# bf16 copies of reloaded projection weights, 64 columns of ones in the first two attentions, and a third attention one slot later

**Profile.** How to read it: one execution, slowest core, us unless ns; L and a number is a source line. 1 busy time by engine, 2 the same in 40 slices (tenths; PEclk the granted TensorE clock), 3 DMA queues, 4 the chain that set the end, 5 groups by cost and what they waited for, 6 DMA issues and landing times.

```text
span 2952.7 us, 46893 instructions; the slowest of 8 cores (2926.6 to 2952.7 us)
## 1 busy us (share of the span) xinstructions
PE 2773.1 (94%) x12760; PEld 1266.7 (43%) x12760; DVE 1486.4 (50%) x2427; ACT 1782.3 (60%) x2950; POOL 325.7 (11%) x473
## 2 busy tenths in 40 slices
PE   7899999999999997888889999999999999999997
PEld 3344444444444443333334444444444444444443
DVE  4345656565556668557556735525425424414442
ACT  2235766676666655457458566675784885887321
POOL 1101112030202041042032000000000000000000
PEclk9999999999999999999999999999999999999998
DMA  9996566565666664865764735536436335324664
GB/s 173 203 271 181 177 177 199 162 193 173 193 187 183 194 186 146 205 188 151 187 185 132 237 110 180 161 115 193 129 120 189 108 113 171 119 82 142 193 215 144
DMA packets 180518, 499.66 MB, mean 169 GB/s; under 512 B 24012, under 2 KB 24268, under 8 KB 179192
## 3 DMA queue, kind: packets, MB, share of 16 engines
q1 hardware_dynamic: 153840, 399.62, 43.6%
q0 software_dynamic: 25856, 96.00, 15.4%
q10 hardware_dynamic: 576, 1.05, 0.1%
HBM read 455.70 MB, written 108.27 MB: 191 GB/s over the span
## 4 chain that ended last, share of the span: by engine, by line
PE 74%; DMA 8%; DVE 6%; ACT 5%; issue 5%; POOL 1%; ACTq 0%; DVEq 0%; SPq 0%; POOLq 0%
PE ps L1212 29%; PE ps L1227 18%; PE ps L1183 8%; PE ps L1192 7%; PE ps L1237 6%; PE ps L1310 3%; DMA AR<-gu 2%; DMA AR<-dn 2%; PE ps L1153 1%; PE ps L1285 1%; DMA AR<-gu2b 1%; DMA dn1b<-AR 1%; DMA AR<-Vd 1%; ACT AR L1394 1%; DVE AR L1671 1%
## 5 line engine op out<-in xcount | busy, mean ns | idle before, releaser
L1212 PE MATMUL ps<-AR 128*128 128x512 bf16 x5632 | 1366.5, 381 | 60.2 <-DVE AR L1856 19.6
L1212 PEld LDWEIGHTS ps<-AR 128*128 128x128 bf16 x5632 | 548.3, 98 | 709.2 <-issue 99.8
L1394 ACT ACTIVATE AR<-ps 128x512 bf16<-128x512 f32 (+3 forms) x1152 | 623.0, 565 | 180.0 <-PE ps L1183 139.8
L1227 PE MATMUL ps<-AR 128*128 128x512 bf16 x2816 | 708.7, 382 | 19.0 <-DMA AR<-dn1b 10.5
L1183 PE MATMUL ps<-AR 96*128 96x512 bf16 (+4 forms) x1152 | 421.5, 366 | 45.7 <-ACT AR L1394 30.3
L1192 PE MATMUL ps<-AR 128*96 128x512 bf16 (+3 forms) x1152 | 419.1, 364 | 4.9 <-DVE AR L1832 4.5
L1227 PEld LDWEIGHTS ps<-AR 128*128 128x128 bf16 x2816 | 275.1, 98 | 340.8 <-issue 36.6
L1856 DVE SCALAR_TENSOR_TENSOR AR<-AR,ps 128x512 f32<-128x512 f32 x198 | 136.0, 687 | 399.7 <-ACT AR L1511 398.5
L1349 ACT ACTIVATE AR<-ps 128x512 f32<-128x512 f32 x192 | 113.8, 592 | 228.2 <-PE ps L1227 117.6
L1511 ACT ACTIVATE AR<-ps 128x512 f32<-128x512 f32 x198 | 117.9, 596 | 208.1 <-PE ps L1212 199.1
L1852 DVE TENSOR_TENSOR AR<-AR,ps 128x512 bf16<-128x512 f32 x154 | 105.4, 686 | 257.8 <-ACT AR L1509 150.4
(11 more groups left out here) (140 smaller groups left out, 2228.2 us busy)
## 6 DMA issues: line engine op xcount, KB each, us to landing
AR<-gu2b SPq DMA_DIRECT2D x176, 512.0 KB, 4.0
AR<-gu1b SPq DMA_DIRECT2D x132, 512.0 KB, 4.7
AR<-dn2b SPq DMA_DIRECT2D x128, 352.0 KB, 3.1
AR<-dn1b SPq DMA_DIRECT2D x112, 352.0 KB, 3.7
h<-AR SPq DMA_DIRECT2D x128, 256.0 KB, 4.4
AR<-h SPq DMA_DIRECT2D x128, 256.0 KB, 4.5
AR<-xT SPq DMA_DIRECT2D x116, 256.0 KB, 5.8
AR<-woutb SPq DMA_DIRECT2D x32, 512.0 KB, 4.3
```

The costliest lines, as they stand in the source:

```text
L1212: ins = e.matmul(ps, lhsT=Wv[:, o:o + 128], rhs=XN[kc], start=kc == 0, stop=kc == 7)
L1227: ins = e.matmul(ps, lhsT=Wv[:, o:o + 128], rhs=HID[j], start=j == 0, stop=j == 21)
L1394: e.activation(out=pt(a, t)[:, qlo:T], in_=ps[:, qlo:T], func=AF.Exp, scale=SCALE).then_inc(s_p, 1)
```

**Starting point.**

- time, median of 3 runs (lowest, highest): 2953.7 us (2952.18, 2956.39)
- the profiled execution: its time; the span of its slowest core: 2954.73 us; 2952.7 us
- spans of the eight cores: 2926.6 to 2952.7 us
- TensorE matmul busy: 2773.1 us (94%)
- VectorE, ScalarE, GpSimd busy: 1486.4 (50%), 1782.3 (60%), 325.7 us (11%)
- TensorE busy, granted clock: 925 to 1110 us: 176.37 of 185 us, 0.99
- the same, 1110 to 1295 us: 155.54 of 185 us, 0.96
- the same, 1295 to 1480 us: 157.94 of 185 us, 0.94
- the same, 1480 to 1665 us: 168.23 of 185 us, 0.97
- the same, 1665 to 1850 us: 176.89 of 185 us, 0.98
- the same, 1850 to 2035 us: 182.19 of 185 us, 0.99

**Computes.**

```python
def reference(x, ...):
    f = swiglu(rms_norm(h, g_ffn1_pre), w_ffn1_gate, w_ffn1_up, w_ffn1_down)      # 1024 -> 2816 -> 1024
    h = h + 0.5 * rms_norm(f, g_ffn1_post)
    m = hybrid_mixer(rms_norm(h, g_mix_pre), positions, w_in, ...)
    h = h + rms_norm(m, g_mix_post)
    f = swiglu(rms_norm(h, g_ffn2_pre), w_ffn2_gate, w_ffn2_up, w_ffn2_down)
    return h + 0.5 * rms_norm(f, g_ffn2_post)

def hybrid_mixer(h, ...):
    x_lru, gate, q_lat, kv_lat, k_rope_raw = jnp.split(h @ w_in, cuts, axis=-1)   # 512, 512, 384, 256, 32
    y_lru = rg_lru(causal_depthwise_conv(x_lru, ...), ...) * jax.nn.gelu(gate)
    y_mla = mla(q_lat, kv_lat, k_rope_raw, positions, ...)
    return jnp.concatenate([y_lru, y_mla], axis=-1) @ w_out

def mla(...):                            # 8 heads, key 64 + 32 rotary, value 64
    q = rms_norm(q_lat) @ w_q_b; kv = rms_norm(kv_lat) @ w_kv_b
    sc = (q_nope @ k_nope.T + q_pe @ k_pe.T) * 96 ** -0.5
    mask = key_chunk[None, :] <= q_chunk[:, None]        # causal in chunks of 64
    return softmax(where(mask, sc, -1e30)) @ v
```

**Modification.** Copies of the latent weights and of the query and key/value weights are written to DRAM in bf16 in tiles 4 and 5, from SBUF, and each reload reads a copy; query and key/value weights come in one transfer. Values of tiles 0 and 1 are stored a second time with 64 ones between two heads (`Ve`), which attentions 0 and 1 read, so that the value product gives sums on 64 rows and the normalisation works on 64 rows at once. Attention 2 begins one slot later and uses slot 8 of tile 9; the chain of tile 9, the key loads beside it and two weight conversions of tile 8 move with it or are moved.

```diff
@@ -44,7 +44,7 @@
 WRITE_BACK = (0, 8, 9, 11, 12, 13, 15, 5, 6, 7, 18, 19, 20, 21, 10, 1, 4, 14, 16, 17, 2, 3)
 INPUT_STEP = 7
 STORE_STEP = 16
-CONVERT = [(n, s) for n in range(2, NT) for s in (2, 9, 20, 25, 28)] + [(NT, s) for s in (6, 10, 14, 18)]
+CONVERT = [(n, s) for n in range(2, NT) for s in (2, 9, 20, 25, 28)] + [(NT, s) for s in (6, 10, 17, 20)]
 DOWN_SLOT = (0, 1, 2, 3, 4, 5, 6, 0, 1, 2, 3, 4, 0, 1, 2, 3)
 MIXER_WEIGHTS = {1: ("lat", 0), 8: ("lru", 0), 14: ("q", 0), 18: ("lru", 1), 20: ("kv", 0), 22: ("lru", 2), 25: ("lru", 3)}
 WEIGHT_ORDER = [MIXER_WEIGHTS[s] for s in sorted(MIXER_WEIGHTS)]
...
@@ -136,7 +136,12 @@
 
 def chain_slot(n):
 
-    return 12 if n in LATE else 8
+    return 12 if n in LATE else 9 if n == NT + 1 else 8
+
+
+def behind(n):
+
+    return 2 if n in LATE else 1 if n == NT + 1 else 0
 
 
 def attention_slots(a):
...
@@ -145,7 +150,7 @@
     if a < 2:
         return [(n, s) for s in range(3, 12)]
     if a == 2:
-        return [(n - 1, s) for s in (28, 29)] + [(n, s) for s in range(8)]
+        return [(n - 1, 29)] + [(n, s) for s in range(9)]
     return [(n - 1, s) for s in range(22 if a == 3 else 18, 30)] + [(n, s) for s in range(8)]
 
 
...
@@ -493,9 +503,9 @@
         VV = [b16(KVP[b] + 4096, 2560).rearrange("p (s x) -> p s x", s=4) for b in range(NT)]
         ATT1 = 93696
         PAIR_Q = [b16(o, 1024).rearrange("p (h t) -> p h t", h=2) for o in (81408, 82432)]
-        UNITS = (48640, 50304, 51968, 85504)
+        UNITS = (48640, 50432, 52224, 85504)
         UNITS2 = (58880, 60544)
-        PT01 = [b16(o, T) for o in (53632, 54144, 30720, 31232)]
+        PT01 = [b16(o, T) for o in (54016, 30720, 31232, 31744)]
         PT2 = [b16(o, T) for o in (53760, 54272, 62208, 103936)]
 
         def unit_keys(a, p):
...
@@ -541,14 +551,21 @@
         def values_and_ones(a, kc, h):
 
             if streamed(a, kc):
-                return unit_values(a, unit_place(a, h // 2, kc // 4))[:, kc % 4, 64 * (h % 2):64 * (h % 2) + 96]
+                wide = 128 if a < 2 else 96
+                return unit_values(a, unit_place(a, h // 2, kc // 4))[:, kc % 4, 64 * (h % 2):64 * (h % 2) + wide]
             o = 640 * (kc % 4) + 160 * (h // 2) + 64 * (h % 2)
             return b16(KVP[kc // 4] + 4096 + o, 96)
 
-        def both_heads(V):
+        def both_heads(V, ones):
 
             ap = V[:, 0:64]
-            return bass.AP(ap.tensor, ap.offset, [[ROW, 128], [160, 4], [96, 2], [1, 64]])
+            return bass.AP(ap.tensor, ap.offset, [[ROW, 128], [128 + ones, 4], [64 + ones, 2], [1, 64]])
+
+        def values_stored(i, s):
+
+            return 16 * (2 * i + s // 2 + 2 * (2 * i + s // 2 if i < 2 else 4))
+
+        SUMS, INVERSE = RSQ[64:128, :], RSKV[64:128, :]
 
 
         d_vec, d_bd, d_pw, d_tbl = sem("d_vec"), sem("d_bd"), sem("d_pw"), sem("d_tbl")
...
@@ -927,7 +944,14 @@
                     if 36 <= v < 40:
                         s = v - 36
                         e.wait_ge(s_vo, 4 * i + s + 1)
-                        e.dma_start(out=Vd[i, s, :, :], in_=VS[s % 2]).then_inc(d_vs[s % 2], 16)
+                        if i < 2:
+                            e.dma_start(out=Ve[i, s, :, :], in_=VE[s % 2]).then_inc(d_vs[s % 2], 16)
+                            dst = Vd[i, s, :, :].rearrange("p (j x) -> p j x", j=4)
+                            src = VE[s % 2].rearrange("p (j x) -> p j x", j=4)
+                            e.dma_start(out=dst[:, :, 0:96], in_=src[:, :, 0:96]).then_inc(d_vs[s % 2], 16)
+                            e.dma_start(out=dst[:, :, 96:160], in_=src[:, :, 128:192]).then_inc(d_vs[s % 2], 16)
+                        else:
+                            e.dma_start(out=Vd[i, s, :, :], in_=VS[s % 2]).then_inc(d_vs[s % 2], 16)
                     if v >= 29 and (v - 29) % 6 == 0 and (v - 29) // 6 < 4:
                         c = (v - 29) // 6
                         e.wait_ge(s_yl, 4 * i + c + 1)
...
@@ -986,13 +1011,16 @@
                     if j == 0:
                         for b in (0, 1):
                             e.wait_ge(d_kts[b], 16 * 2 * (a + 1))
-                            e.wait_ge(d_vs[b], 16 * 2 * (a + 1))
+                            e.wait_ge(d_vs[b], values_stored(a + 1, 0))
                         e.wait_ge(d_krs, 16 * (a + 1))
                     if old is None:
                         e.dma_start(out=unit_keys(a, p)[96:100, :, :], in_=later[:, 0:1024].rearrange("p (h t) -> p h t", h=2)).then_inc(d_un[p], 16)
                     e.dma_start(out=unit_keys(a, p)[0:64, :, :], in_=KTd[t, 2 * j:2 * j + 2, :, :].rearrange("h p t -> p h t")).then_inc(d_un[p], 16)
                     e.dma_start(out=unit_keys(a, p)[64:96, :, :], in_=KRd[t, :, :].unsqueeze(1).broadcast_to([32, 2, T])).then_inc(d_un[p], 16)
-                    e.dma_start(out=unit_values(a, p), in_=Vd[t, :, :, 160 * j:160 * j + 160].rearrange("s p x -> p s x")).then_inc(d_un[p], 16)
+                    if a < 2:
+                        e.dma_start(out=unit_values(a, p), in_=Ve[t, :, :, 192 * j:192 * j + 192].rearrange("s p x -> p s x")).then_inc(d_un[p], 16)
+                    else:
+                        e.dma_start(out=unit_values(a, p), in_=Vd[t, :, :, 160 * j:160 * j + 160].rearrange("s p x -> p s x")).then_inc(d_un[p], 16)
 
                 def load_pair(a, j):
 
...
@@ -1037,16 +1065,14 @@
                 def reload_lat(a):
 
                     e.wait_ge(s_pv, pairs_before(a + 1))
-                    e.wait_ge(d_pw, 16 * (7 + 3 * a))
-                    e.dma_start(out=WLAT, in_=wlat[:, :]).then_inc(d_pw, 16)
+                    e.wait_ge(d_pw, 16 * (9 + 2 * a))
+                    e.dma_start(out=WLAT, in_=wlatc[:, :]).then_inc(d_pw, 16)
 
                 def reload_projections(a):
 
                     e.wait_ge(s_wo, 8 * a + 8)
-                    e.wait_ge(d_pw, 16 * (8 + 3 * a))
-                    e.dma_start(out=WQ, in_=wqb[:, :]).then_inc(d_pw, 16)
-                    e.wait_ge(d_pw, 16 * (9 + 3 * a))
-                    e.dma_start(out=WKV, in_=wkvb[:, :]).then_inc(d_pw, 16)
+                    e.wait_ge(d_pw, 16 * (10 + 2 * a))
+                    e.dma_start(out=WQKV, in_=wqkvc[:, :]).then_inc(d_pw, 16)
 
                 for c in range(8):
                     e.wait_ge(d_hi[c], 16)
...
@@ -1088,6 +1114,12 @@
                                 e.dma_start(out=WKV, in_=wkvb[:, :]).then_inc(d_pw, 16)
                         if n == 1 and s == 10:
                             e.dma_start(out=BD[:], in_=bdw[:, :]).then_inc(d_bd, 16)
+                        if n in (4, 5) and s == 4:
+                            e.wait_ge(d_pw, 16 * (7 + n - 4))
+                            if n == 4:
+                                e.dma_start(out=wlatc[:, :], in_=WLAT).then_inc(d_pw, 16)
+                            else:
+                                e.dma_start(out=wqkvc[:, :], in_=WQKV).then_inc(d_pw, 16)
                         if (n, s) in CONVERT:
                             e.wait_ge(s_u, 22 * n + min(s, 21))
                             convert(CONVERT.index((n, s)))
...
@@ -1107,9 +1139,9 @@
                             if s == 5:
                                 load_queries(3, 0)
                                 load_queries(3, 4)
-                            if s == 9:
+                            if s == 10:
                                 load_keys(3)
-                            if s == 12:
+                            if s == 13:
                                 load_keys(2)
                             if s == 16:
                                 e.dma_start(out=QT[96:100, :, :], in_=barred[:, :].rearrange("p (h t) -> p h t", h=8)).then_inc(d_bar, 16)
...
@@ -1189,7 +1221,7 @@
                     qlo = max(0, kc * 128 - a * T)
                     ps = take(("pv", a, h)) if kc == 0 else bank(("pv", a, h))
                     e.wait_ge(s_p, G + 1)
-                    e.matmul(ps[0:96, qlo:T], lhsT=values_and_ones(a, kc, h), rhs=pt(a, t)[:, qlo:T], start=kc == 0, stop=kc == nkc - 1).then_inc(s_pv, 1)
+                    e.matmul(ps[0:128 if a < 2 else 96, qlo:T], lhsT=values_and_ones(a, kc, h), rhs=pt(a, t)[:, qlo:T], start=kc == 0, stop=kc == nkc - 1).then_inc(s_pv, 1)
 
                 def attention(a, t):
                     if t < 32 * (a + 1):
...
@@ -1437,10 +1469,14 @@
                     if v == 24:
                         if i > 0:
                             e.wait_ge(s_qn, 3 * i)
+                        if i > 5:
+                            e.wait_ge(s_y, 8 * (i - 5))
                         rstd(("q", i), 384, RSQ)
                     if v == 26:
                         if i > 0:
                             e.wait_ge(s_kvn, 2 * i)
+                        if i > 5:
+                            e.wait_ge(s_y, 8 * (i - 5))
                         rstd(("kv", i), 256, RSKV)
                     if 27 <= v < 31:
                         for h in (2 * (v - 27), 2 * (v - 27) + 1):
...
@@ -1458,8 +1494,8 @@
```

(66 more changed lines are left out.)

**Predicted.** TensorE, busy for 94% of the span, was taken to bound the kernel. Gains of 12 + 3 + 3 - 1 = 17 us and some 2 us of clock took 2953.7 to 2935 us, range 2921 to 2949.

**Effect.** The kernel now needs 0.56% less time.

The changed kernel takes 2936.4 us (median of 2935.9, 2936.4 and 2938.3); the ratio to the kernel before is 0.9944, 95% interval 0.9928 to 0.9960, so it is 17 us faster. Every kernel time here is the median of runs without a slowed die; one further run of the changed kernel, at 3246.5 us with a whole die at a granted clock of 0.86, and such runs of the other kernels are left out.

The account below looks back on a forecast made before the run.

Parts of the forecast that it names:

- the rival of a transfer that is limited by packets: Reloads limited by packets, not bytes: DMA stalls stay; with tile 9's late stall 2957 us; chance of slower 0.04.
- read as bf16, half the bytes enter: Latent weight reload: 1536 KB of bf16 read instead of twice that, estimated at 9 to 12 us against 17.4 us.
- The normalisation: Attention heads: one 0.68 us multiply less for 16 heads, 11 us of VectorE; 3 us off TensorE's 14.3 us wait.
- That 64 rows cost what 32 do: Normalisation of a head: instructions on 64 rows should cost what those on 32 rows do.
- The slot shift: Third attention starts a slot later, behind cached keys and values that TensorE idles 6.2 us for: 3 us off.
- the later chain: Chain after the third attention has one slot less before the next norm's sum: 1 us back.
- the 2 us: Third attention and chain: 3 us off for the later start, 1 us back for the chain.
- a stall of a few us: Last slots of tile 9: the later chain stalls them by a few us, part of the 2957 us adverse case.
- A term put at nothing: Tiles 1 to 5: two weight copies to DRAM and split value stores added where TensorE waits for little.
- The reload term: Weight reloads around tiles 7 to 9: bf16 copies take 12 us off 20.2 us of TensorE idling for dn1b and gu2b.
- 2 us of clock: Whole kernel: some 2 us more gained as the clock drops less behind shorter gaps.

**Why the prediction was right, and the two of its terms that were not.**

**The outcome.** The forecast was 2935 us; 2936.4 us was measured. The main cause of the gain is the halved reload of projection weights: with the bf16 copies alone the kernel takes 2940.5 us, ratio 0.9952 (0.9933 to 0.9971), of 0.9944 for the whole change. The forecast had put the new reload of the latent weights at 9 to 12 us and taken 12 us off the 20.2 us that TensorE waited for weight blocks. Before, the latent weights took 15.5 us (median) from issue to landing and the blocks that TensorE needed next, on another engine's queue, came late: 9.7 us of waiting for a gate block, 10.5 us for down blocks in the slowest core. After, they take 8.2 us (7.9 and 8.5), shorter than the estimate, and the slowest core waits 0 and 5.0 us. So the rival of a transfer that is limited by packets and gets no shorter did not come true. In the stretch of tile 8 behind that reload (slots 12 to 16) the mean time falls from 40.2 to 33.5 us, in the stretch of tile 7 behind the other reload (slots 17 to 25) from 65.6 to 60.0 us.

The Trainium skill, page "DMA: Bandwidth & Descriptors", section "Issuing engines are not separate DMA queues", says that transfers of the scalar, sync and gpsimd engines end up on the same 16 DMA engines and interleave there. The traces agree: beside a reload and a conversion issued by GpSimd, TensorE waited up to 9.7 us for a block on SyncE's queue, and this wait went when the reload was halved.

**Bytes, not only the cast.** The step "read as bf16, half the bytes enter" was tested by reading the latent copy twice, one transfer behind the other: with no cast at all, 4.0 of the 6.7 us of the stretch in tile 8 came back and the whole kernel took 2945.6 us, against 2940.5 us with the copies alone. The second transfer ran beside the conversion of a weight block, which matters below. The rest, 2.7 us, is not split between the cast and the way in which the bytes are spread over time.

**What the stall needs.** It is a collision of two large transfers. In the kernel before, the conversion of a weight block, 11 to 12 us long, is issued 10.4 us after the latent reload, which is still running. These are the issues of GpSimd in its slowest core (start us, us):

```profile
1404.56 0.54 POOL L1041 DMA_DIRECT2D AR<-wlat  x1
1414.95 0.52 POOL L902 DMA_DIRECT2D dn2b<-dn  x1 [9.85 <-PE ps L1212]
...
1460.51 0.54 POOL L1047 DMA_DIRECT2D AR<-wqb  x1
1468.35 0.53 POOL L1049 DMA_DIRECT2D AR<-wkvb  x1 [7.30 <-DMA AR<-wqb]
```

With the two conversions of tile 8 alone moved to later slots, and the reloads still float32, the stretch falls to 34.9 us, but the next one rises from 57.0 to 61.0 us and the time stays (0.9995, 0.9978 to 1.0012): the collision was moved. With the reload halved it goes: with the copies alone the reload lands 7.5 to 9.7 us after issue, and the conversion is issued 10.4 us after it, as before. This rival explanation, the conversion beside it, is therefore part of the cause and not against it.

In tile 7 the pile is higher. GpSimd waited for the query weights to land before it issued the key/value weights, and two conversions came right behind (kernel before, same core):

```profile
1227.84 0.53 POOL L1049 DMA_DIRECT2D AR<-wkvb  x1 [6.88 <-DMA AR<-wqb]
1228.38 0.51 POOL L902 DMA_DIRECT2D dn2b<-dn  x1
1231.48 0.51 POOL L902 DMA_DIRECT2D dn2b<-dn  x1 [2.58 <-PE ps L1212]
```

With the copies alone both weights come in one transfer issued at 1217.73 us, and the two conversions follow at 1223.61 and 1228.79 us. How much of the 5.0 us won there (65.6 to 60.6 us) is due to fewer bytes and how much to the single transfer was not tested.

**The normalisation: right way, undersized.** One multiply of 0.68 us less for each of 16 heads was put at 3 us of TensorE's time. With the ones alone the kernel took 2949.3 us, a ratio of 0.9975 (0.9950 to 0.9999), and the stretches with the two attentions fell by 3.9 + 1.6 = 5.5 us, half of the 11 us that VectorE saves. The sum had counted only the wait for hidden products, which fell from 14.3 to 10.3 us in the slowest core. It had left out the wait of the value products for banks that the normalisation frees (1080 to 1620 us, before, then with the ones alone):

```profile
PE ps L1192 <- DVE AR L1832: 4.5, 3, 2.2
...
PE ps L1211 <- DVE AR L1857: 2.0, 2, 1.5
```

That 64 rows cost what 32 do held: 0.714 us for the transpose against 0.713 us.

**The slot shift: the step that failed.** The forecast took 3 us off for starting attention 2 behind its keys, and gave 1 us back for the later chain. With the shift, the moved conversions and the moved key loads alone the kernel took 2955.4 us, ratio 1.0000 (0.9967 to 1.0033), and taking them out of the changed kernel left its time where it was (2935.0 us). So the 2 us were not there; the traces show three things that stand against them. First, the wait at the start of attention 2 changed its name and kept its size: 5.0 us in the slowest core before (for cached keys and values), 7.2 us after, for a ScalarE copy of queries; over the eight cores the means are 4.7 and 4.5 us. ScalarE waited 11.2 us for the store that frees the copy's buffer; the store was issued behind the key loads on GpSimd's queue and landed 16.2 us later. The waits of ScalarE, 1495 to 1515 us, after:

```profile
ACT AR L1486 <- DMA QTd<-AR: 11.2, 1, 11.2
```

and the chain of waits of the same stretch (start us, us, what):

```profile
1489.36 1.29 POOL AR L927
...
1492.36 1.28 POOL AR L936
...
1494.26 16.22 DMA QTd<-AR
```

The exponentials of attention 2 stand behind that copy on ScalarE. Before, such a store also took up to 12.1 us, but ScalarE waited for it in no core: attention 2 had begun a slot earlier, and its first exponentials stood ahead of the copy. After, ScalarE waits 6.7 to 11.2 us for the store in every core, and with the shift, the conversions and the key loads alone 6.9 to 11.7 us. The later start put the copy in front. Second, work left tile 8 and came back in tile 9: 7 steps of attention with two matmuls each, 3.0 us at 0.216 us a matmul (16 take 3.45 us in the chain of waits). With the shift alone the last four slots of tile 8 were shorter by 0.5 us only, while slots 0 to 12 of tile 9 grew by 2.8 us in sum (3.3 less in slots 0 to 7, 6.1 more in 8 to 12) and slots 22 to 29, where the forecast had feared a stall of a few us, by another 1.3 us (0.8 us in the changed kernel). In the changed kernel the chain's first slot takes 9.7 us where it took 6.9 us before. The first and the last of these waits, 2.4 us, lie in that slot (1580 to 1640 us, after):

```profile
PE ps L1244 <- DVE AR L1908: 1.5, 1, 1.5
PE ps L1224 <- DVE AR L1884: 1.2, 1, 1.2
...
PE ps L1342 <- DVE AR L1884: 0.9, 1, 0.9
```

Third, TensorE waits for converted down blocks at the end of tile 8 (1440 to 1600 us): 0.7 to 2.5 us in each core of the changed kernel, and nothing in the kernel before or in the one without the shift and the moved conversions. The shift, the chain behind it, the conversions and the key loads were not all tried apart from each other.

**A term put at nothing.** The stores of the copies and the split value stores were taken as free. Tiles 1 to 5 together take 1.4 us more after than before (771.8 against 770.5 us, means of the six cores). With the ones alone it is 1.3 us and with the copies alone 0.1 us, so the value stores cost it.

**Why the sum still fitted.** The reload term was put at 12 us plus 2 us of clock, and the copies alone brought 14 us, with 9 to 20 us as the interval; the normalisation was put at 3 us, and the two attention stretches fell by 5.5 us; the shift brought none of its 2 us. By the medians of runs done together the copies brought 12.5 us (2953.0 to 2940.5 us) and the ones 3.7 us (2953.0 to 2949.3 us), so no term is known to the microsecond. The errors of the last two go opposite ways and nearly cancel, which is luck. The clock was not tested apart: in the slowest core the granted clock rose from 0.94 to 0.97 between 1295 and 1480 us and stayed at 0.96 between 1110 and 1295 us.

**What to carry to other kernels.**

A large transfer on one engine's queue can be paid by whoever needs the next block on another; here it cost up to 9.7 us at one block. Look for the bulk transfers that run just before a block comes late, and keep a cast copy of whatever is reloaded. Moving one of two colliding transfers only helps if nothing else runs where it goes; test it alone, as here 5.3 us of stall went and 4.0 us came back in the next slots. And before a start is delayed past a wait, ask what else issued at that time will end last, and what the delay puts in front of it on each engine: the slow store harmed nobody until the shift put its waiter ahead of the exponentials.

**What the runs showed beyond what was expected.**

The kernel's time is set by the longer cores of the neighbouring pairs 0 and 1, 2 and 3, and so on. In 15 runs of the kernel before, of 2948.5 to 2958.4 us, the longer core of a pair is on average 13.0 us longer than its partner; with the copies alone it is 9.4 us, with the ones alone 14.5 us. In each of the eight profiled executions two pairs have complete matmul records, and in all 16 the core whose first gate matmul starts later takes longer for tile 7. In the kernel before, for example, core 1 starts at 23.3 us and takes 224.6 us for tile 7, core 0 starts at 21.2 us and takes 217.9 us. The long stall of that kernel in tile 8 shows the same: slot 13 takes 16.8 us in core 1 and 7.0 us in core 0. So halved reloads help the slowest core more than the mean: with the copies alone the mean of all cores falls by 9.3 us (2940.0 to 2930.7 us), the mean span of the slowest core by 11.6 us (2950.5 to 2938.9 us).

The Trainium skill, page "Trainium Architecture — The Big Picture", section "The hierarchy (trn2)", says that two neighbouring cores share one HBM stack; whether that sharing makes the difference between partners was not tested.
